# Merge gates and embedding gate evicted as tanh(x/2) in a two-layer streaming-encoder trunk

### What does this kernel compute?

```python
for i in range(DEPTH):
    h = _rmsnorm(x, norm_g[i])
    proj = h @ w_in[i] + b_in[i]
    u, v, za, ab, ab_gate, zb, g_a, g_b = jnp.split(proj, SPLIT_IDX, axis=-1)
    y_a = _spatial_gating_branch(gelu(u), gelu(v), za, ...)      # ... * silu(za)
    y_b = _conformer_conv_branch(ab, ab_gate, zb, ...)
    # ab * sigmoid(ab_gate) -> causal conv, width 31 -> group norm -> silu, * silu(zb)
    merged = sigmoid(g_a) * (y_a @ w_pa[i]) + sigmoid(g_b) * (y_b @ w_pb[i])
    x = x + merged @ w_out[i]
    ple_gate = sigmoid(_rmsnorm(x, ple_norm_g[i]) @ w_ple_gate[i])
    x = x + ple_gate * (p[i] @ w_ple[i])
return _rmsnorm(x, final_g)
```

### What was edited?

The two merge gates and the embedding's gate are written by ScalarE as tanh(x/2), with the bias halved ahead of time into a new small tile, where they were written as sigmoid(x). As sigmoid(x) = (1 + tanh(x/2))/2, the VectorE instructions that read the gate add one to it and multiply (`scalar_tensor_tensor` for `tensor_tensor`); the factor of a half is taken in the two residual additions, which become `scalar_tensor_tensor` as well. The gate of the convolution's input (`gt`) stays a sigmoid.

```diff
+    halfb = sb("halfb", [128, 32], F32)
...
+    def half_bias(l, name, c):
+        k = 16 * l + dict(ga=0, gb=8)[name] + c
+        return halfb[:, k:k + 1]
...
         def gate_half(p, name, hh):
...
-                h.activation(out=sig[:, c, :p.nt], in_=banks[b][:, :p.nt], func=AF.Sigmoid,
-                             bias=bcol(p.l, BCH[name] + c)).then_inc(done[b])
+                h.activation(out=sig[:, c, :p.nt], in_=banks[b][:, :p.nt], func=AF.Tanh,
+                             bias=half_bias(p.l, name, c), scale=0.5).then_inc(done[b])
...
         def ple_gates(p):
...
-                h.activation(out=sig[:, c, :p.nt], in_=banks[b][:, :p.nt], func=AF.Sigmoid).then_inc(done[b])
+                h.activation(out=sig[:, c, :p.nt], in_=banks[b][:, :p.nt], func=AF.Tanh,
+                             scale=0.5).then_inc(done[b])
...
         h.wait_ge(const_dma, 16)
+        h.wait_ge(halved, 2)
         for p in passes:
...
         def gated_half(p, hh):
...
-                h.tensor_tensor(out=F16[:, c, :nt], in0=banks[b][:, :nt], in1=sig[:, c, :nt],
-                                op=ALU.mult).then_inc(done[b])
+                h.scalar_tensor_tensor(out=F16[:, c, :nt], in0=sig[:, c, :nt], scalar=1.0, in1=banks[b][:, :nt],
+                                       op0=ALU.add, op1=ALU.mult).then_inc(done[b])
...
         def ple_add(p):
...
-                h.tensor_tensor(out=tmp[:, c % 2, :p.nt], in0=banks[b][:, :p.nt], in1=sig[:, c, :p.nt],
-                                op=ALU.mult).then_inc(done[b])
+                h.scalar_tensor_tensor(out=tmp[:, c % 2, :p.nt], in0=sig[:, c, :p.nt], scalar=1.0,
+                                       in1=banks[b][:, :p.nt], op0=ALU.add, op1=ALU.mult).then_inc(done[b])
                 h.wait_ge(done[b], k + 1)
-                h.tensor_tensor(out=xT[p.xb][:, c, :p.nt], in0=xT[p.xb][:, c, :p.nt], in1=tmp[:, c % 2, :p.nt],
-                                op=ALU.add).then_inc(x_done)
+                h.scalar_tensor_tensor(out=xT[p.xb][:, c, :p.nt], in0=tmp[:, c % 2, :p.nt], scalar=0.5,
+                                       in1=xT[p.xb][:, c, :p.nt], op0=ALU.mult, op1=ALU.add).then_inc(x_done)
...
         def layer(p):
...
-                h.tensor_tensor(out=tmp[:, c % 2, :nt], in0=banks[b][:, :nt], in1=sig[:, c, :nt],
-                                op=ALU.mult).then_inc(done[b])
+                h.scalar_tensor_tensor(out=tmp[:, c % 2, :nt], in0=sig[:, c, :nt], scalar=1.0,
+                                       in1=banks[b][:, :nt], op0=ALU.add, op1=ALU.mult).then_inc(done[b])
...
-                h.tensor_tensor(out=xT[p.xb][:, c, :nt], in0=xT[p.xb][:, c, :nt], in1=banks[b][:, :nt],
-                                op=ALU.add).then_inc(done[b])
+                h.scalar_tensor_tensor(out=xT[p.xb][:, c, :nt], in0=banks[b][:, :nt], scalar=0.5,
+                                       in1=xT[p.xb][:, c, :nt], op0=ALU.mult, op1=ALU.add).then_inc(done[b])
...
         h.wait_ge(const_dma, 16)
+        for l in range(NL):
+            c = C_BIN + l * 64 + BCH['ga']
+            h.tensor_scalar(out=halfb[:, 16 * l:16 * l + 16], in0=consts[:, c:c + 16], scalar1=0.5, scalar2=None,
+                            op0=ALU.mult).then_inc(halved)
         norm(passes[0].n1)
```

More of the change, by code:

```diff
@@ L329, in build_program @@
     setup_dve = sem("setup_dve")
+    halved = sem("halved")
     aside = sem("aside")
```

### What does the profiler show before the change?

How to read it: one execution, slowest core, us unless ns; L and a number is a source line. 1 busy time by engine, 2 the same in 40 slices (tenths; PEclk the granted TensorE clock), 3 DMA queues, 4 the chain that set the end, 5 groups by cost and what they waited for, 6 DMA issues and landing times.

```text
span 3476.5 us, 55173 instructions; the slowest of 8 cores (3459.1 to 3476.5 us)
## 1 busy us (share of the span) xinstructions
PE 3249.8 (93%) x19166; PEld 1510.4 (43%) x19166; DVE 1367.6 (39%) x2317; ACT 1847.3 (53%) x2673; POOL 68.6 (2%) x106
## 2 busy tenths in 40 slices
PE   5478699999999999999999999999999999999997
PEld 2234544444444444444444444444444444444442
DVE  5314233433344343434443344344434443453424
ACT  3144556455554645555465656555565556556553
POOL 0000000000000000000000000000000000000000
PEclk9789799999999999999999999999999999999998
DMA  9989876776777676786756547374553837365462
GB/s 211 247 204 243 287 218 180 230 228 176 236 187 235 178 231 187 195 240 170 235 165 205 176 152 236 136 232 153 193 184 141 246 129 244 141 209 175 168 192 77
DMA packets 175422, 684.45 MB, mean 197 GB/s; under 512 B 23474, under 2 KB 93106, under 8 KB 113586
## 3 DMA queue, kind: packets, MB, share of 16 engines
q1 hardware_dynamic: 148820, 558.69, 50.6%
q0 software_dynamic: 26336, 122.23, 15.1%
HBM read 599.95 MB, written 90.18 MB: 199 GB/s over the span
## 4 chain that ended last, share of the span: by engine, by line
PE 85%; DMA 6%; ACT 4%; issue 3%; SPq 2%; DVE 1%; ACTq 0%; DVEq 0%; POOL 0%; POOLq 0%
PE ps L430 60%; PE ps L455 8%; PE ps L528 7%; PE ps L498 6%; DMA wring<-wts 2%; PE ps L466 2%; SPq L1238 1%; DMA wring<-wscr 1%; DMA wscr<-hsh 1%; PE ps L538 1%; PE ps L510 1%; ACT sdev L723 1%; PE ps L500 1%; ACT L733 1%; ACT L629 1%
## 5 line engine op out<-in xcount | busy, mean ns | idle before, releaser
L430 PE MATMUL ps<-Bh,wring 128*128 128x512 bf16 (+1 forms) x8160 | 1747.8, 375 | 94.6 <-DVE hglu L1043 32.4
L430 PEld LDWEIGHTS ps<-Bh,wring 128*128 128x128 bf16 x8160 | 788.7, 100 | 1023.6 <-issue 149.7
L645 ACT ACTIVATE By<-xT 128x512 bf16<-128x512 f32 (+2 forms) x344 | 185.5, 597 | 321.6 <-DVE xT L1033 318.6
L430 PE MATMUL ps<-Bu,wring 128*128 128x512 bf16 (+1 forms) x1632 | 348.3, 373 | 3.2 <-ACT sig L696 3.2
L928 DVE TENSOR_TENSOR F<-ps,sig 128x512 f32<-128x512 f32 (+1 forms) x136 | 90.9, 668 | 602.2 <-PE ps L430 602.2
L528 PE MATMUL ps<-hsh,wring 128*32 128x512 bf16 (+1 forms) x4352 | 238.1, 378 | 40.5 <-DMA hsh<-hglu 16.7
L850 DVE SCALAR_TENSOR_TENSOR Bh<-xT,consts_sb,rstd 128x512 bf16<-128x512 f32 (+1 forms) x272 | 176.9, 723 | 198.8 <-ACT rstd L642 198.8
L498 PE MATMUL ps<-wring,Bh 128*128 128x512 bf16 x1040 | 246.7, 380 | 6.5 <-DMA wring<-wts 4.0
L430 PEld LDWEIGHTS ps<-Bu,wring 128*128 128x128 bf16 x1632 | 157.1, 100 | 187.8 <-issue 10.3
L907 DVE SCALAR_TENSOR_TENSOR sdev<-ps,consts_sb,sdev 128x512 f32<-128x512 f32 (+1 forms) x136 | 98.9, 727 | 246.8 <-ACT sdev L726 246.8
L696 ACT ACTIVATE sig<-ps,consts_sb 128x512 f32<-128x512 f32 (+1 forms) x272 | 166.7, 667 | 48.5 <-PE ps L430 46.9
(11 more groups left out here) (109 smaller groups left out, 2904.4 us busy)
## 6 DMA issues: line engine op xcount, KB each, us to landing
wring<-wscr SPq DMA_DIRECT2D x422, 1024.0 KB, 6.2
hsh<-hglu SPq DMA_DIRECT2D x512, 135.0 KB, 6.0
wring<-wts POOLq DMA_DIRECT2D x24, 1024.0 KB, 15.2
wscr<-wring SPq DMA_DIRECT2D x24, 1024.0 KB, 12.5
wscr<-wts POOLq DMA_DIRECT2D x24, 1024.0 KB, 11.3
x<-xT POOLq DMA_DIRECT2D x8, 2048.0 KB, 12.2
xT<-x POOLq DMA_DIRECT2D x8, 2048.0 KB, 13.4
outT<-xT POOLq DMA_DIRECT2D x8, 2048.0 KB, 14.0
```

What stands on the lines that cost most here:

```text
L430: ins = h.matmul(banks[b][:, :nt], lhsT=wv[:, kc, m * 128:(m + 1) * 128], rhs=rhs[:, kc, :nt], start=(kc == 0), stop=(kc == nk - 1))
L645: h.activation(out=By[:, kc, :n.nt], in_=norm_in(n, kc), func=AF.Square).then_inc(squares)
```

### How fast was the old version?

| | before |
|---|---|
| time, median of 3 runs | 3483.64 us (3475.75 to 3618.41) |
| profiled execution, its own time | 3478.34 us |
| its span, slowest core (core 4) | 3476.5 us |
| TensorE matmul busy | 3249.8 us (93%) |
| ScalarE busy | 1847.3 us (53%) |
| VectorE busy | 1367.6 us (39%) |
| chain that ended last | TensorE 85%, DMA 6%, ScalarE 4%, issue 3%, VectorE 1% |

### What was expected?

TensorE, busy 93% of the span, was taken to bound the kernel, so only its waits count: about -8 us for By plus 1 us for VectorE gives -7 us, from some 3480 to 3473 us, range 3458 to 3488.

### Did it help?

About level: a run takes 0.34% less time than it did.

| | before | after |
|---|---|---|
| time, median | 3477.55 us (7 runs, 3475.75 to 3795.63) | 3467.31 us (7 runs, 3463.58 to 3970.01) |
| profiled execution, its own time | 3478.34 us | 3463.58 us |
| its span, slowest core | 3476.5 us (core 4) | 3462.1 us (core 1) |
| ScalarE busy | 1847.3 us | 1721.8 us |
| ratio | | 0.9966, 95% interval 0.9952 to 0.998 |

The ratio is the time after over the time before. It leaves out the executions in which a die (four of the eight cores) ran at a lower clock; the highest times of both ranges are such executions. The change is worth 0.34% of 3478 us, some 12 us (7 to 17).

The account below looks back on a forecast made before the run.

Parts of the forecast that it names:

- Six loads a pass go: ScalarE's gate evictions share silu's table, assuming it holds tanh: six loads a pass, about 100 in all, some 130 us.
- Nearly all of that ScalarE time off TensorE's path: Of the some 130 us of ScalarE loads saved, only the load feeding TensorE's wait for By counts.
- The wait for By, 8.2 us: TensorE's wait in 17 passes, about 0.5 us each, vanishes as By comes 1.28 us sooner; about -8 us.
- VectorE pays 59 ns an instruction: Five VectorE instructions of each chunk go from 692 to 751 ns; only TensorE's 8.0 us wait for pa's bank grows, 1 us.
- The wait for the logarithm stays: TensorE's 26.9 us wait is unchanged: its load follows the last gate of gb's first half, which follows TensorE.
- the merge keeps its slack: VectorE's run of eight merge instructions has slack behind the product pb, so their longer times cost nothing.

### Why was the prediction right, and where its sum was off?

The prediction was a small gain, 7 us, to 3473 us in a range of 3458 to 3488. Measured was 3467.31 us, ratio 0.9966 (0.9952 to 0.998), some 12 us. The range is 30 us wide and would have held a change that does nothing as well, so that the time lies in it says little; the waits and the runs say that its mechanism was right, and that it held only part of the gain.

**The main cause.** The gain is one table load a pass, 1.28 us on ScalarE between the last merge gate and the silu that makes `By`, the operand that TensorE then multiplies. TensorE stood waiting for `By` in each of the 17 passes, 8.2 us in total, and after the change once, 1.6 us. Around that wait TensorE's work got 15.5 us shorter over the 17 passes (mean of the eight cores): 9.8 us were the wait itself, and 5.7 us were falls of TensorE's clock that became fewer with it. Two runs show that it is this load and no other. With only the gate block ahead of that silu a sigmoid again, 82 of the 99 loads still gone and ScalarE 102 us less busy than before, the ratio was 1.002 (0.9998 to 1.0043). With only that block a tanh, ScalarE 25 us less busy than before, it was 0.9963 (0.9948 to 0.9977), all of the gain. A third run put one load more a pass into the kernel before, ahead of `By`, and the time rose by 0.91% (1.0073 to 1.011).

**Six loads a pass go: right, on a guess.** The prediction assumed that tanh is served by the table that silu needs, which no row of the kernel before showed; that it held was luck as far as those rows go. After the change 99 loads were gone, the silu of the convolution ran without a load right behind the tanh, and ScalarE was busy 1721.8 us instead of 1847.3. The Trainium skill, page "ScalarE: Activation LUTs", section "Table sets: the hidden batching unit", lists tanh beside exp and beside sigmoid and shows no set for silu; the trace settles that silu's table has it too.

**Nearly all of that ScalarE time off TensorE's path: right.** 82 of the 99 loads were hidden behind other waits; the run that kept just those away was not faster than the kernel before. One of them in each pass stood ahead of the evictions of gb's first half, for the last of which TensorE waits too: 7.8 us before, 8.0 after. TensorE is busy 93% of the span, and ScalarE's 125 us came to 12 us.

**The wait for By, 8.2 us: right wait, size too small.** This is the term that was mis-sized. A wait in the list is counted from the modelled end of the matmul ahead of it, and matmuls overlap: 16 of them are shown as 3.62 us, but in a run of 32 the second 16 start 3.45 us behind the first (6.91 / 2). A gap breaks that overlap, so the row's 0.48 us cost 0.48 + 0.17 = 0.65 us. The first half of pb went from 7.55 to 6.91 us, and the undisturbed pass from 198.5 to 197.9 us. In a pass in which the clock had fallen shortly before, the wait was 0.19 us and the gain 0.34 us (7.25 to 6.91). Over all 17 passes the first half of pb took 124.4 us before and 114.6 after (mean of the eight cores): 9.8 us instead of 8.

**The clock, not in the sum at all.** The prediction put nothing for it and gave no reason. In some passes TensorE's granted clock fell to half, 1.2 GHz, for some 3.4 us behind its wait for the logarithm, about 1.7 us lost (32 matmuls took 8.75 us instead of 7.07). That happened 5.3 times in the last 12 passes before (mean of three cores) and 2.3 times after; 5.7 and 2.3 times in the two runs that put back and took away the one load, 5.3 times with VectorE's instructions changed alone, and 7.3 times with a load more, where the fall that was looked at came behind the wait for By itself. So the count goes with the wait for By in all six kernels, and it is the same one load that changes both. The second half of gb, which these falls lengthen, took 125.4 us before and 119.7 after over 17 passes: 5.7 us. Why a wait of 0.5 us changes how often the clock falls in later passes, some 10 us ahead of their own wait for By, was not settled.

**VectorE pays 59 ns an instruction: wrong, by a little.** The price was read from scalar_tensor_tensor groups at 751 ns, against 692 for the tensor_tensor. All of those took their scalar from a column in memory (`consts_sb`). With a constant as the scalar, as in the change, the same operation took 682 to 693 ns, what the tensor_tensor took. So the 1 us that was added to the wait for pa's product did not come: 8.0 us before, 7.8 after, and 7.9 in the run that changed VectorE's instructions alone, whose ratio was 1.0014 (0.9987 to 1.004).

**The wait for the logarithm stays, and the merge keeps its slack: right.** 26.9 us before and 27.0 after; its own load still follows the last gate of gb's first half. For the merged operand TensorE waited 0.4 us in all after the change.

Together: 9.8 us for the wait and 5.7 us for the clock, with nothing paid on VectorE, against 8 - 1 = 7 in the prediction. These 15.5 us are read from the two profiled executions, where the mean span of the eight cores fell by 14.3 us (the 1.2 us between them were not followed up); by the ratio of the measured times the gain is 12 us (7 to 17).

### What carries over to other kernels?

Count a removed table load by the wait that it feeds, not by ScalarE's busy time: one of six loads a pass was worth everything here. Look at the granted clock beside the wait: 5.7 of the 15.5 us came from falls of the clock that went with it. When a matmul's wait is read from a list of waits, add the overlap that the gap breaks, by comparing the start-to-start time of the same run of matmuls with and without a gap. Take the price of an instruction from a row with the same kind of scalar operand, constant or column, not only the same operation.

### What did the runs show of the hardware?

- One table serves silu and tanh: four silu activations ran right behind four tanh with no load between, 34 times.
- A change of table cost what the load shows and no more: a load of 1.28 us, and the next activation starts 0.01 to 0.02 us behind it; one load and one element more ahead of `By` made TensorE's wait 1.6 us a pass longer. The Trainium skill, page "ScalarE: Activation LUTs", section "What ACT_TABLE_LOAD costs", adds a drain of about 1380 ns to the 1283 ns of the load; the load's figure agrees with these rows, the drain does not show in them, and the measurement decides.
- scalar_tensor_tensor on 128x512 float32 inputs took 682 to 693 ns with a constant scalar and 744 to 751 ns with a column scalar (groups of the changed kernel).
- TensorE's clock fell to half for about 3.4 us behind waits of 1.6 to 2 us in a stretch that is otherwise nearly full, in some passes and not in others: 5.3 times in 12 passes before and 2.3 after, with no more change ahead of TensorE than a wait of 0.5 us gone.
